# Layer 0's start reordered: x first, four shift dots on TensorE, norm and KV by feature; two more weight slots and six modulation tiles moved

**Profile.** The page is one execution under the profiler, slowest core; times in us unless marked ns, Lnnn a source line. Parts: engine busy times, 40 slices in busy tenths (PEclk is TensorE's granted clock), DMA queues, the critical chain, the costliest instruction groups (busy, mean ns, idle before and its releaser), DMA issues.

```text
span 663.0 us, 13165 instructions; the slowest of 8 cores (656.7 to 663.0 us)
## 1 busy us (share of the span) xinstructions
PE 596.6 (90%) x5526; PEld 550.5 (83%) x5526; DVE 398.3 (60%) x887; ACT 217.9 (33%) x463; POOL 16.2 (2%) x30
## 2 busy tenths in 40 slices
PE   0419999999999999799999989987999999989996
PEld 0219999988899999699999989976998889967773
DVE  3688847787777645788898869954255411231212
ACT  2336122133332100376667465313022320122212
POOL 0000001012000000000000100000000100000000
PEclk9959999999999999989999989997999999989999
DMA  8999999988799999837777999999999999999980
GB/s 253 325 337 322 329 295 339 342 272 273 220 325 340 342 328 333 279 120 263 258 239 266 250 340 339 317 343 339 342 344 328 340 293 317 339 317 335 338 281 17
DMA packets 36251, 197.56 MB, mean 298 GB/s; under 512 B 5088, under 2 KB 5728, under 8 KB 19296
## 3 DMA queue, kind: packets, MB, share of 16 engines
q1 hardware_dynamic: 35760, 196.16, 89.3%
q10 hardware_dynamic: 432, 0.55, 0.4%
HBM read 196.43 MB, written 0.26 MB: 297 GB/s over the span
## 4 chain that ended last, share of the span: by engine, by line
PE 84%; DMA 6%; DVE 4%; SPq 3%; issue 2%; ACT 1%; DVEq 0%; ACTq 0%
PE PS L721 43%; PE PS L701 14%; PE PS L702 6%; DMA ADA<-ada 3%; PE PS L739 3%; PE PS L755 3%; SPq L562 3%; DMA WS<-weights 3%; PE PS L647 3%; PE PS L845 2%; PE PS L846 2%; PE PS L844 2%; PE PS L674 2%; PE PS L857 2%; PE PS L658 1%
## 5 line engine op out<-in xcount | busy, mean ns | idle before, releaser
L721 PEld LDWEIGHTS PS<-HF,WS 128*64 128x64 f32 (+1 forms) x2164 | 183.0, 162 | 22.3 <-issue 18.8
L721 PE MATMUL PS<-HF,WS 128*64 128x66 f32 (+3 forms) x2164 | 192.3, 266 | 6.0 <-ACT HF L954 3.1
L701 PE MATMUL PS<-H,WH 128*128 128x392 f32 x352 | 105.0, 369 | 4.3 <-DVE H L1186 4.3
L1127 DVE CUSTOM_DVE_ANT_0 ADA<-ADA,COND 128x1024 f32<-128x1024 f32 x80 | 95.7, 1224 | 17.7 <-DMA ADA<-ada 17.7
L702 PE MATMUL PS<-H,WL 128*128 128x196 f32 x352 | 90.0, 256 | 0.0
L1115 DVE TENSOR_TENSOR WL<-WS,WH 128x2048 fp32r<-128x2048 f32 (+1 forms) x39 | 86.8, 2229 | 1.5 <-ACT WH L905 1.4
L905 ACT ACTIVATE WH<-WS 128x2048 fp32r<-128x2048 f32 (+1 forms) x39 | 72.4, 1867 | 37.6 <-DMA WS<-weights 37.6
L701 PEld LDWEIGHTS PS<-H,WH 128*128 128x128 f32 x352 | 67.7, 192 | 4.5 <-issue 4.5
L702 PEld LDWEIGHTS PS<-H,WL 128*128 128x128 f32 x352 | 68.8, 195 | 0.0
L701 PE MATMUL PS<-FF,WH 128*128 128x388 f32 x176 | 54.7, 379 | 6.4 <-DVE WL L1115 4.3
L1367 DVE SCALAR_TENSOR_TENSOR CV<-PS,COL,CV 128x194 f32<-128x194 f32 (+1 forms) x88 | 24.8, 344 | 51.3 <-ACT CV L997 51.3
(11 more groups left out here) (156 smaller groups left out, 719.1 us busy)
## 6 DMA issues: line engine op xcount, KB each, us to landing
WS<-weights SPq DMA_DIRECT2D x129, 1024.0 KB, 11.5
ADA<-ada SPq DMA_DIRECT2D x96, 512.0 KB, 11.9
WS<-weights SPq DMA_DIRECT2D x4, 768.0 KB, 14.4
LN<-ln SPq DMA_DIRECT2D x2, 1024.0 KB, 15.4
X<-x SPq DMA_DIRECT2D x1, 1296.0 KB, 17.0
MIXW<-mixw SPq DMA_DIRECT2D x2, 512.0 KB, 13.6
MIXB<-mixb SPq DMA_DIRECT2D x1, 784.0 KB, 12.1
CST<-consts SPq DMA_DIRECT2D x1, 768.0 KB, 28.2
```

The costliest lines, as they stand in the source:

```text
L701: mm(dst, WH[:, w, k, wc], x2, start=done + k == 0, stop=False)
L721: ins = mm(PS[p0:p0 + width, 2 * u.slot + j, 0:n], WS[w_slot[b]][:, k, c:c + width], src[:, done + k, c0:c0 + n], start=done + k == 0, sto ...
L1127: v.tensor_tensor_reduce(tile, tile, COND[:], 1.0, 0.0, ALU.mult, ALU.add, accum_out=ADA_SUM[:, n:n + 1]).then_inc(ada_sum, 1)
```

**Old kernel.**

| what | before |
|---|---|
| median of 3 runs | 666.88 us |
| profiled execution, its own time | 664.79 us |
| its span, slowest core (of 656.7 to 663.0) | 663.0 us |
| TensorE matmul busy | 596.6 us (90%) |
| VectorE busy | 398.3 us (60%) |
| ScalarE busy | 217.9 us (33%) |
| moved by DMA | 197.56 MB, mean 298 GB/s |
| weight blocks of 1 MB | 129, median 11.5 us from issue to landing |
| modulation tiles of 512 KB | 96, median 11.9 us from issue to landing |
| mean granted TensorE clock | 0.965 of full |

**Reference program.**

```python
c_act = jax.nn.silu(c)
for l in range(DEPTH):
    mod = (c_act @ ada_w[l] + ada_b[l])[:, None, :]
    sh1, sc1, g1, sh2, sc2, g2 = jnp.split(mod, 6, axis=-1)
    h = rms_norm(x, norm1_w[l]) * (1 + sc1) + sh1
    proj = h @ w_in[l]
    q, k, v, z, gates = jnp.split(proj, [Q_END, K_END, V_END, Z_END], axis=-1)
    ...                                    # attention; gelu(z) and spatial gating
    merged = gate_a * (y_sgu @ proj_a[l]) + gate_b * (y_attn @ proj_b[l])
    x = x + g1 * (merged @ w_out[l])
    h2 = rms_norm(x, norm2_w[l]) * (1 + sc2) + sh2
    x = x + g2 * conv_ffn(h2, ...)
return rms_norm(x, final_norm_w)
```

**Patch.** x is loaded first, in two halves, and its squares begin with the first half. The 16 tiles of the first norm no longer have a place each, but two rings of four (scale, shift), in another part of the memory. Four of the eight shift tiles (0, 1, 3, 5) are stored transposed and multiplied on TensorE with silu(c) as a column; twelve dots stay on VectorE. Scale column, norm, low half and KV's matmuls now follow one another feature by feature. One U block comes ahead of ZV. The rotary tables are made within the norm. Two more weight slots lie in the room of H (the planes) from ZV's end to O's end. Six tiles that were loaded in D are loaded in U, PA and PB.

```diff
-ADA_DOTS = {"ZV": (2, 3, 3, 3), "U": (1,) * 4, "Q": (1,) * 4, "GA": (3,) * 4, "GB": (3,) * 4, "PA": (3, 2, 3, 2),
-            "PB": (1, 2, 1, 2), "O": (1,) * 4, "UP": (0, 1) * 5 + (0,)}
-ADA_DOTS_DOWN = (2, 1, 1)
+ADA_DOTS = {"ZV": (2, 3, 3, 3), "U": (0, 2, 2, 2), "Q": (1,) * 4, "GA": (3,) * 4, "GB": (3,) * 4, "PA": (3,) * 4,
+            "PB": (2,) * 4, "O": (2, 1, 1, 0), "UP": (0, 1) * 5 + (0,)}
+START_RING = 4
+PE_SHIFTS = (0, 1, 3, 5)
+ADA_DOTS_DOWN = (1, 1, 0)
...
         for kind in ("ZV", "U", "Q"):
-            for i in range(4):
+            if l == 0 and kind == "ZV":
+                add("U", l, 0, 1)
+            for i in range(1 if l == 0 and kind == "U" else 0, 4):
                 add(kind, l, i, 1)
...
+            (h_at, h_at + 4 * DT * 2 * NI[0], first_b[(0, "ZV", 3)], first_b[(0, "O", 3)] + 1),
...
+            sp.dma_start(X[:, 0:DT // 2], x[:, 0:DT // 2]).then_inc(x_in[0], 16)
             sp.dma_start(COND[:], cond.to_broadcast([P, D])).then_inc(cond_in, 16)
-            for n, j in enumerate(first_dots):
-                if n == DT // 2:
-                    sp.dma_start(X[:], x).then_inc(x_in, 16)
-                sp.dma_start(ADA0[:, j, :], ada0[j]).then_inc(ada0_in[j], 16)
+            sp.dma_start(X[:, DT // 2:], x[:, DT // 2:]).then_inc(x_in[1], 16)
+            load_scale(0)
+            load_scale(1)
+            load_shift(0)
+            load_scale(2)
+            load_block(0)
+            for k in range(3, DT):
+                load_scale(k)
+                load_shift(k - 2)
+            load_shift(DT - 2)
+            load_shift(DT - 1)
...
+            def shift_dot(k):
+                if k == 0:
+                    pe.wait_ge(condc_ready, 1)
+                pe.wait_ge(shift_in[k % START_RING], 16 * (k // START_RING + 1))
+                for c in range(DT):
+                    ins = mm(PS[:, 4 + k % 4, k:k + 1], ADA0[:, 1, k % START_RING, c * P:(c + 1) * P], CONDC[:, c:c + 1],
+                             start=c == 0, stop=c == DT - 1)
+                ins.then_inc(shift_sum, 1)
+            def keys_values(u, k):
+                b, n = u.blocks[0], NI[0]
+                w = piece(b)
+                if k == 0:
+                    pe.wait_ge(w_hi, pieces.index(b) + 1)
+                    wait_lo(pe, b)
+                pe.wait_ge(h_ready, k + 1)
+                for j in range(2):
+                    wc = slice(j * P, (j + 1) * P)
+                    dst = PS[:, 2 * u.slot + j, 0:n]
+                    mm(dst, WH[:, w, k, wc], H[:, k, 0, :], start=k == 0, stop=False)
+                    mm(dst, WH[:, w, k, wc], H[:, k, 1, :], start=False, stop=False)
+                    ins = mm(dst, WL[w_slot[b]][:, k, wc], H[:, k, 0, :], start=False, stop=k == DT - 1)
+                if k == DT - 1:
+                    ins.then_inc(w_done, 1)
...
                 elif u.kind == "KV":
-                    ...
+                    for k in range(DT):
+                        if k in PE_SHIFTS:
+                            shift_dot(k)
+                        if k >= 2:
+                            keys_values(u, k - 2)
+                    keys_values(u, DT - 2)
+                    keys_values(u, DT - 1)
...
+            def first_norm(rms, u):
+                for k in range(3):
+                    scale_dot(k)
+                ...
+                consume(rms)
+                for k in range(DT):
+                    scale_column(k)
+                    norm_tile(u, k)
+                    if k + 3 < DT:
+                        scale_dot(k + 3)
+                    if k + 1 < DT and k + 1 not in PE_SHIFTS:
+                        shift_tile(k + 1)
+                    if k:
+                        first_low(k - 1)
+                    shift_column(k)
+                    if k == 1:
+                        halve(0)
+                first_low(DT - 1)
...
             dve.wait_ge(cond_ready, 1)
-            for n, j in enumerate(first_dots):
-                ...
+            first_norm(users[0], users[1])
```

More of the change, by code:

```diff
@@ L150, in add_norm @@
             add_sums(l)
-        else:
-            for n in (SC1, SH1):
-                add("ADA", 0, n)
         add("NORM", l, i)
@@ L271, in link, with trunk_kernel @@
         self.eng.wait_ge(self.sem, self.n)
-def trunk_kernel(nc, x, positions, consts, cols, cond, weights, ada0, ada, sinks, ln, mixw, mixb, fnw, out):
+def trunk_kernel(nc, x, positions, consts, cols, cond, condc, weights, ada0, ada, sinks, ln, mixw, mixb, fnw, out):
     users, blocks, tiles = schedule()
@@ L279, in trunk_kernel @@
     groups = [u.i for u in users if u.kind == "ADA"]
-    first_dots = [j for g in groups[:ADA_FIRST] for j in range(DT * g, DT * (g + 1))]
     first_b = {(l, kind, i): b for b, (l, kind, i, _) in reversed(list(enumerate(blocks)))}
@@ L296, in trunk_kernel @@
     X = at("X", [P, DT, COLS_X], F32)
-    shared = o[0]
-    ADA0 = place("ADA0", [P, ADA_FIRST * DT, D], F32, shared)
     block_bytes = 4 * DT * BC
@@ L314, in trunk_kernel @@
         if l == 0:
+            ADA0 = place("ADA0", [P, ADA_FIRST, START_RING, D], F32, after_h)
             YS.append(at(f"YS{l}", [P, DT, NM[l]], F32))
@@ L347, in trunk_kernel @@
     MWM = at("MWM", [P, 4, 2, CHUNK], F32)
-    assert o[0] - shared >= DT * ADA_FIRST * D * 4
+    assert o[0] - (mixers + 4 * DT * NM[0]) >= ADA_FIRST * START_RING * D * 4
     ANGLE = place("ANGLE", [P, 3, COLS_X], F32, o[0])
@@ L359, in trunk_kernel @@
     WH = at("WH", [P, SPLIT, DT, BC], F32R)
-    w_at, slot_from, ada_slots = [], [], []
+    w_at, slot_from, slot_to, ada_slots = [], [], [], []
     for n in range(RING):
@@ L363, in trunk_kernel @@
         slot_from.append(None)
+        slot_to.append(len(blocks))
         o[0] += block_bytes
     last_down = first_b[(1, "KV", 0)] - 1
[L366 to L369, removed]
+    for offset, end, after, to in (
+            (h_at, h_at + 4 * DT * 2 * NI[0], first_b[(0, "ZV", 3)], first_b[(0, "O", 3)] + 1),
+            (h_at + 2 * y_bytes, h_at + 4 * DT * 2 * NI[0], first_b[(0, "UP", FT // 2 - 1)], len(blocks)),
+            (mixers_free, ln_at, last_down, len(blocks)),
+            (wh_at, wh_at + SPLIT * block_bytes, pieces[-1], len(blocks)),
+            (ada_at, ada_at + 4 * ADA_RING * D, tiles[-1] - LO_AHEAD, len(blocks))):
         offset = -(-offset // 32) * 32
@@ L375, in trunk_kernel @@
             slot_from.append(after)
+            slot_to.append(to)
             offset += block_bytes
@@ L381, in trunk_kernel @@
     for b in range(len(blocks)):
-        slot = min((n for n, a in enumerate(slot_from) if a is None or a < b), key=lambda n: -1 if slot_from[n] is None else slot_from[n])
+        slot = min((n for n, a in enumerate(slot_from) if (a is None or a < b) and b < slot_to[n]), key=lambda n: -1 if slot_from[n] is None else slot_from[n])
         w_slot.append(slot)
@@ L422, in trunk_kernel @@
     WSC = at("WSC", [P, DT], F32)
+    WB = at("WB", [P, DT], F32)
+    CONDC = at("CONDC", [P, DT], F32)
     EPSC = at("EPSC", [P, 1], F32)
@@ L471, in trunk_kernel @@
         t_copied, t_sum, n_copied, t_turned = sem("t_copied"), sem("t_sum"), sem("n_copied"), sem("t_turned")
-        ada0_in = [sem(f"ada0_in{n}") for n in range(ADA_FIRST * DT)]
-        cond_in, cond_ready, ada0_sum, mod_ready = sem("cond_in"), sem("cond_ready"), sem("ada0_sum"), sem("mod_ready")
+        scale_in = [sem(f"scale_in{n}") for n in range(START_RING)]
+        shift_in = [sem(f"shift_in{n}") for n in range(START_RING)]
+        scale_sum, shift_sum, shift_dots, shift_ready = (sem(n) for n in ("scale_sum", "shift_sum", "shift_dots", "shift_ready"))
+        cond_in, cond_ready, mod_ready = sem("cond_in"), sem("cond_ready"), sem("mod_ready")
+        condc_in, condc_ready = sem("condc_in"), sem("condc_ready")
         ada_loaded = [sem(f"ada_loaded{n}") for n in range(ADA_RING)]
@@ L486, in trunk_kernel @@
         cv_pre, cv_silu, f_hi, f_ready = sem("cv_pre"), sem("cv_silu"), sem("f_hi"), sem("f_ready")
-        cols_in, const_in, masks_in, pos_in, x_in, sinks_in = (
-            sem(n) for n in ("cols_in", "const_in", "masks_in", "pos_in", "x_in", "sinks_in"))
+        cols_in, const_in, masks_in, pos_in, sinks_in = (
+            sem(n) for n in ("cols_in", "const_in", "masks_in", "pos_in", "sinks_in"))
+        x_in = [sem(f"x_in{h}") for h in range(2)]
         ones_set, angle_ready, sine_ready = (sem(n) for n in ("ones_set", "angle_ready", "sine_ready"))
@@ L507, in wait_mod, with wait_shift @@
             eng.wait_ge(mod_ready, groups.index(n) + 1)
+        def wait_shift(eng, k):
+            if k in PE_SHIFTS:
+                eng.wait_ge(shift_sum, PE_SHIFTS.index(k) + 1)
+            else:
+                eng.wait_ge(shift_dots, sum(j not in PE_SHIFTS for j in range(k + 1)))
         def user(kind, l, i):
@@ L557, in _, with load_scale, load_shift, load_block @@
         def _(sp):
-            sp.dma_start(COND[:], cond.to_broadcast([P, D])).then_inc(cond_in, 16)
```

(117 more changed lines are left out.)

**Estimate beforehand.** VectorE and transfers bound the start, TensorE the stretch from 57 us to the norm, transfers D; layer 2 unchanged. 666.9 - 7 (start) - 5 (D) gives 655 us, range 648 to 663.

**Outcome.** New time over old: 1.0129, so slower.

The kernel takes 675.54 us (median of 9 runs), the kernel before 666.36 us beside it (median of 10). The ratio is 1.0129, 95% interval 1.0111 to 1.0148: slower by 1.3%, where 655 us and a faster kernel were forecast. The profiled execution took 677.28 us; its cores span 659.7 to 675.5 us, against 656.7 to 663.0 before. At times the chip ran some cores at a lowered clock: the ratio leaves out two such runs of the change, and of the three sets in which the experiments were run, the first and the third are of that kind (the kernel before itself took 712.4 and 683.4 us), so only waits of their less slowed cores are read, and no times.

What follows compares the result with a forecast made beforehand.

Steps and rivals of the forecast that it cites:

- That tiles and slots cost nothing: U, PA and PB: four moved tiles cost 6 us, which slots fetching at share 0.77 should just cover; nothing lost.
- That the slots are free prefetch: Two new weight slots: blocks are fetched in the stretch with a transfer share of 0.77, with nothing counted lost.
- Minus 7 us at the start: Start, up to KV's end: KV ends near 50 us against 57.09, the U block only moved; -7 us.
- the way to the reciprocal: Start: x, squares, root and three dots should let the reciprocal end near 24 us.
- What was to follow it: Start, behind the reciprocal: nine dots 11 us, eight features 11 us, one halving 2.2 us; last low half near 48.
- Minus 5 us in D: D, bound by transfers: six tiles fewer are 9 us, TensorE's idle time there is 4.9 us; -5 us.
- strongest case for slower: Before the norm: transfer time short, 7 us given back, PA and PB starve 6 more, D returns 3; slower 0.06.

**Why the prediction was wrong.**

The main cause of the measured outcome: the six modulation tiles moved forward out of D. The start order alone, with the slots and the table of tiles as before, takes 0.9996 of the time before. With the moved tiles added to it, it takes 1.0124, and with the two new weight slots as well, which is the change, 1.0129. The tiles make VectorE late ahead of attention: TensorE waits 10.8 us for Q's rotation on the slowest core (9.7 to 13.1 us over all eight), where no core waited before or with the start order alone. The six tiles gain 6.3 us in D, and on the slowest core 10.7 us are lost before the scores and 5.1 us at the start. The slots decide where the tiles hurt: without them TensorE waits about half as long there, and 3.3 to 4.9 us in O instead.

- **That tiles and slots cost nothing.** The prediction set four of the six tiles, 6 us of transfer in PA and PB, against the free transfer time that the slots would use, and counted nothing lost. This is the step that failed. For PA and PB it was right: together they take 46.1 us as before. O takes 23.5 us against 22.9 before, and 30.8 without the slots. But two of the six tiles went to U, ahead of the scores, and the order of VectorE was left out. VectorE works in order, and with the transfers at full share (1.01, before 1.00) a tile took 20.8 us from issue to landing there instead of 10.8. The dots of these tiles stand ahead of Q's rotation. With U's two tiles taken back the wait was 3.6 us or less, with the old table and the slots 4.8 us or less, both on four cores with a mean granted clock of 0.949 to 0.964, about that of the change (0.951 to 0.960).
- **That the slots are free prefetch.** They are not: three blocks are issued between 93 and 103 us, ahead of the tiles that VectorE needed next. Without the slots the wait was 4.5 to 6.5 us on seven of eight cores. The time stayed the same, as O lost about what the scores gained.
- **Minus 7 us at the start.** Half of the mechanism held: KV's first matmul came 9.4 us earlier, KV was done 1.9 us earlier, not 7. The term that was mis-sized is the way to the reciprocal: its end was put near 24 us and came at 29.6, since the constants landed so late that both TensorE's sums and VectorE's angles began at 17.2 us (VectorE had begun the angles at 11.2 before). Only twelve dots stood ahead of the reciprocal before, not thirteen. What was to follow it, 24 us up to the last low half, took 24.6 us. The part overlooked is what follows KV. The next weight blocks are issued at 43.08 us, behind the rings of tiles, where before the first four were issued from 23.09 us on. On the slowest core a copy of V on ScalarE then stands behind the halving of a late block; TensorE waits 3.6 us for it and goes on at a granted clock of 0.50, and ZV begins 5.1 us late. Taken alone, the start order measures 0.9996.
- **Minus 5 us in D.** Right: -6.3 us, on the stretch from D's first matmul to layer 1's KV, and TensorE is busy 30.00 us from 420 to 450 where it was 25.99.
- **Slowest core.** The prediction summed one core. The start order spreads them: ZV's first matmul lies between 57.7 and 67.7 us with the start order alone, against 55.5 to 60.1 before. In each pair (0 and 1, 2 and 3, 4 and 5, 6 and 7) one core is 3.6 to 9.8 us behind the other, against 2.1 to 4.5 before. The Trainium skill says, in "HBM Reference", Specifications, that the two cores of a domain share its bandwidth and get about 358 GB/s each when both stream. The traces agree in size: the fullest slices show 344 GB/s before and 361 after. That the sharing makes the spread was only argued.

The prediction's strongest case for slower, 670 us, named the right resource (transfer time ahead of the norm) and the wrong place: it had PA and PB starve, and it gave D 3 us.

**What to carry to other kernels.**

A small load that an in-order engine needs can be late by what stands ahead of it in the queue; here a modulation tile took 20.8 us to land instead of 10.8. Before adding a prefetch slot or a load, look at the time from issue to landing in that stretch, and at which operation stands behind the one that waits. Where the transfers are at full share, a load moved out of one stage is paid in another, so ask of every stage that gets one what its first wait would be, above all ahead of a serial step such as the first scores. And when a start is reordered to begin sooner, see when the loads behind it are issued, on the slowest core.

**What the runs showed of the hardware.**

- At the same rate (326 and 328 GB/s) and nearly the same share (1.00 and 1.01), a 512 KB tile took 10.8 or 20.8 us to land: the share says nothing of how deep the queue is.
- After TensorE had waited 3.6 us in the U block its granted clock was 0.50 from 61 to 64 us, and after the wait of 10.8 us before the scores 0.50 from 139 to 142 us; it was 1.00 ahead of both waits. So a wait cost more than its own length.
- A load of 227.5 KB, issued on ScalarE's queue at 1.67 us, took 15.4 us to land, with x and the first tiles on SyncE's queue beside it; before, issued at 1.18 us, it took 9.9 us.
- A shift dot of eight matmuls with one moving column took 1.84 us for 16 records at 25.26 us (3.41 us at 39.27, at a granted clock of 0.50), while the weight tile of 128 x 1024 took VectorE 1.22 us: on TensorE it was the longer operation, but off VectorE's order.
